# A hybrid attention and expert step on one core: choice rows loaded to 128 partitions, the order of attention rewritten, one expert load held back

## The chip, the cores and the metric

The kernel runs on one core of a Trainium2 chip. A core has a matrix engine (TensorE, PE in the profile; its weight loads are PEld), a vector engine (VectorE, DVE), a scalar engine (ScalarE, ACT), a general engine (GpSimd, POOL), a queue engine that here issues most DMAs (SyncE, SP), and 16 DMA engines. Data are worked on in an on-chip memory of 128 partitions (SBUF); matrix products land in eight banks of an accumulator memory (PSUM). The metric is the device time of one execution in microseconds. The kernel before takes 690.81 us, the median of three runs (689.77 to 691.32).

## The reference

One layer, for a prompt of 512 tokens and 8 sample sequences of 4 new tokens each (544 rows of 1,024 numbers, float32). Attention of two kinds stands side by side, each is gated, and a mixture of experts follows:

```python
h = x @ w_in                                   # rq rk rv rg | mq mk mv | ga gb
o_r = retention(rq, rk * 128**-0.5, rv)        # 4 heads of 128, chunks of 128, decay per head
      # scores = q k^T * decay; cross = (q * exp(log_g * (pos + 1))) @ state
o_r = silu(rg) * group_norm(o_r) * gn_g
o_m = moba(mq, mk, mv)                         # 8 heads of 64, key blocks of 256, top 3, softmax
merged = sigmoid(ga + b) * (o_r @ w_br_ret) + sigmoid(gb + b) * (o_m @ w_br_moba)
x1 = layer_norm(ALPHA * x + merged @ w_out)
# 32 experts in 4 groups: the best group, its best 2 experts, weights e_w
out = sum over the 2 choices of e_w * (silu(x1 @ w_eg) * (x1 @ w_eu)) @ w_ed
y = layer_norm(ALPHA * x1 + out)
```

The sample sequences attend to 256 past keys from a paged pool and go on from a given retention state. Keys, values and retention states are outputs too.

## The kernel before

Each engine runs its own program (`block.sync`, `block.tensor`, `block.scalar`, `block.gpsimd`, `block.vector`), and semaphores tie them together. An engine does its instructions in the order in which they are written. A DMA that SP issues waits for all that stands ahead of it in SP's program.

Matrix products in full float32 precision are made of three products each: of a high and a low part of the weights and of the activations (L707 to L709). Weight tiles arrive in a ring of four (`w_ring`), and VectorE splits them (L1432 takes the high part, L1434 the low one).

The stages are these. *Projection* (to about 196 us): 28 tiles of `w_in`, in the order of the groups MK, RK, RV, RG, MV, MQ, RQ (keys, retention keys, values, gates, values, queries, retention queries). ScalarE copies both sets of queries out of PSUM. GpSimd then multiplies the retention queries by their decay (four products, L1363), and TensorE waits for that with `s_qd`.

*Attention* (196 to 293 us) is one list, `ORDER` (L440), that all engines walk. Its steps are: S, scores of a kind (`moba` p u qb, `samp` g, `ret` h, `skv` g h, `inner`); B, biases; R, the division of probabilities by their sums, which is a scaling on VectorE (L1505); T, transposes of probabilities (TensorE L702, copied out by ScalarE in L1172); O, products (`pv`, `reto`, `rets`, `sampv`, `sel`, `cross`); N, the norm of the retention rows; W, the split of a weight tile; G, a projection of a gate tile. Scores use four PSUM banks in turn, transposes two and products two. SP meanwhile stores the retention states of a head (L570), and it loads the key pages of the second group of samples behind that (L514). After the list TensorE transposes the normed retention rows ("turned rows", L702), ScalarE copies their high parts (L1212), VectorE makes the low parts (L1611), and gate tile 1 comes then.

*Gates, output product, routing* (293 to 523 us). *Experts* (523 to 652 us): the rows of each expert's tokens are gathered by an indirect DMA from GpSimd's queue (`work<-x_rows,idx_i`), and 16 pairs of experts run through eight weight slots that SP fills. When the output rows are ready (`s_y`) SP issues the loads of experts 3 to 7 and of two norm parameters.

*End* (652 to 687 us): each token's two expert rows (its choices) lie in a DRAM table `rows_d`: first choices in rows 0 to 543, second ones in 544 to 1,087. They come back into `picked`, laid out so that partitions 0 to 63 hold the first choices and 64 to 127 the second; a product with a fold matrix (L1098, L1095) adds the two. Then come VectorE's norm statistics (L1887) and scaling, and the store.

```python
for c in range(2):
    rows = rows_d[c * T + t * P:c * T + t * P + r]
    if t < 4:
        sp.dma_start(picked[c * CAP:(c + 1) * CAP, t], rows.rearrange("(g p) n -> p g n", g=2)
                     ).then_inc(s_yg[t], 16)
```

Of the kernel before, what the change touches and what calls it, by code (L numbers as in the profile page):

```python
# [34 lines left out]
P = 128  # L35
# [28 lines left out]
MK, RK, RV, RG, MV, MQ, RQ = range(7)  # L64
# [4 lines left out]
       ("cmask", RH * P), ("qdec", RH * P), ("room", 6 * P), ("kdec", RH * 4), ("sdecay", RH * NS), ("qdec_s", RH * NS), ("kdec_s", RH),  # L69
# [11 lines left out]
def constants():  # L81
# [17 lines left out]
    put("qdec", P, np.tile(np.stack([np.exp(g * (p + 1)) for g in lg], 0)[None], (P, 1, 1)))  # L99
# [49 lines left out]
def hybrid_step(nc, xT_d, x_d, w_tiles, w_out_d, w_router, b_router, b_merge, gn_g, ln1_g, ln1_b, ln2_g, ln2_b,  # L149
# [3 lines left out]
    with ExitStack() as ctx:  # L153
# [49 lines left out]
        oh_lo, oh_hi = under(0, [("slot_in_pair", [P, 2 * TT, P]), ("pair_of_slot", [P, 2 * TT, EVEN])])  # L203
        sel_t, = under(4096, [("selected", [P, TT, NE])])
# [22 lines left out]
        xg = [work[:, 0:1024], work[:, 1024:2048], w_ring[:, 3, :], work[:, 7168:8192]]  # L227
        cst = sb("cst", [P, NCONST])
# [4 lines left out]
        w_hi, w_lo = [w_hi0, w_hi1], [w_lo0, w_lo1]  # L233
# [44 lines left out]
        past_f = sb("past_f", [P, COLS])  # L278
        row_i = sb("row_i", [P, COLS], I32)
        row_o = sb("row_o", [P, 1], I32)  # L280
        earlier = sb("earlier", [P, 2 * P], F32R)
# [40 lines left out]
        s_qd = sem("retention_queries_decayed")  # L322
# [8 lines left out]
        s_rg = sem("rg_gated")  # L331
        dve_c = sem("dve_chain")
# [152 lines left out]
        for _n in range(KD):  # L485
            TILES += [("r", _n)] + ([("a", _n + 2), ("b", _n + 2)] if _n + 2 < KD else [])
        TILE_AT = {"a": [28 + n for n in range(KD)], "b": [36 + 2 * n for n in range(KD)],
                   "r": [37 + 2 * n for n in range(KD)]}
        M_OF = {tile: m for m, tile in enumerate(TILES)}
# [13 lines left out]
        def _(sp):  # L503
# [194 lines left out]
        def _(pe):  # L698
# [58 lines left out]
            def scores(jb):  # L757
# [13 lines left out]
                elif jb[0] == "ret":  # L771
                    h = jb[1]
                    pe.wait_ge(s_qd, 1)
# [103 lines left out]
            def gate(m):  # L877
                kind, n = TILES[m]
                pe.wait_ge(s_spl, m + 1)
                if m < 2:  # L880
                    pe.wait_ge(s_su, nS)
                else:
                    pe.wait_ge(s_cgs, 2 * n - 1 if kind == "a" else 2 * n)
                b = 0 if kind == "a" else 2
                project_split(m % 2, b, 0, xa_hi, xa_lo)
                project_split(m % 2, b + 1, 1, xa_hi, xa_lo).then_inc(s_tile, 1)

            for kind, jb in ORDER:
                if kind == "S":
# [1080 lines left out]
```

## Time and profile before

| what | us |
|---|---|
| median of three runs | 690.81 |
| the profiled execution | 689.35 |
| its span (first to last instruction) | 687.5 |
| TensorE busy, whole span | 610.0 (89%) |
| VectorE, ScalarE, GpSimd busy | 309.6, 143.4, 75.4 |
| data moved | 124.43 MB |

The span is shorter than the execution by 1.85 us. The rows further down come from views of the same execution. A table of stretches has, for each, its start and end, its length, then the busy time of TensorE, its weight loads, VectorE, ScalarE and GpSimd with the number of instructions, then the granted clock of TensorE as a share of full speed (2.4 GHz is 1.00, 1.2 GHz 0.50), the mean share of time in which the 16 DMA engines were busy, and the rate in GB/s. In a timeline a row is a run of like instructions; what stands in brackets is how long the engine had been idle before and what ended that.

### The profile page before, as it was taken

To read this page: it belongs to the slowest core of one execution; us is meant where nothing else is said; L and a number is where in the kernel's file an instruction comes from. 1 tells how busy PE (TensorE), PEld (TensorE's weight loads), DVE (VectorE), ACT (ScalarE), POOL (GpSimd) and SP (SyncE) were. 2 spreads that over 40 slices of the span, in tenths; PEclk is the share of its full clock that TensorE was granted. 3 is DMA by queue.
4 is the path that set the end of the run, shared out by engine and by line. 5 is a ranking of instruction groups with operands and counts; after the bars stand their busy time and mean duration, and the time that the engine had idled before them with its cause. 6 is when DMAs were issued, how large, how long until landed. Compare 5 with 4: busy or idle time off the path is not lost.

```text
span 687.5 us, 10970 instructions
## 1 busy us (share of the span) xinstructions
PE 610.0 (89%) x4390; PEld 502.6 (73%) x4390; DVE 309.6 (45%) x602; ACT 143.4 (21%) x290; POOL 75.4 (11%) x78
## 2 busy tenths in 40 slices
PE   3999999999998798799999999999933999999863
PEld 2999999999975564699999998788732555554410
DVE  6344343444337568734445544464575122222126
ACT  0111011030155255310001112120111232322202
POOL 0101400021052000000000000000003122221114
PEclk9999999999998999989999999999955999999977
DMA  9425322136307435022333312595078799999195
GB/s 355 160 75 173 117 62 92 61 92 210 115 21 219 119 118 185 32 62 92 123 138 128 106 59 92 208 415 209 33 279 315 276 409 417 414 415 384 69 211 178
DMA packets 45977, 124.43 MB, mean 181 GB/s; under 512 B 6289, under 2 KB 19729, under 8 KB 41714
## 3 DMA queue, kind: packets, MB, share of 16 engines
q1 hardware_dynamic: 39888, 112.23, 46.1%
q0 software_dynamic: 4752, 8.93, 3.5%
q10 hardware_dynamic: 1298, 2.73, 1.0%
q8 instruction: 27, 0.44, 0.3%
q14 instruction: 12, 0.10, 0.0%
HBM read 114.62 MB, written 17.43 MB: 192 GB/s over the span
## 4 chain that ended last, share of the span: by engine, by line
PE 75%; DVE 8%; DMA 8%; issue 3%; ACT 3%; SPq 2%; POOLq 0%; DVEq 0%; ACTq 0%
PE ps L709 13%; PE ps L707 13%; PE ps L708 13%; PE ps L1035 6%; PE ps L702 6%; DMA scratch<-experts 3%; PE ps L1050 3%; DMA arena<-token_rows 3%; PE ps L926 2%; PE ps L983 2%; PE ps L928 2%; PE ps L927 2%; PE ps L985 2%; PE ps L984 2%; PE ps L769 1%
## 5 line engine op out<-in xcount | busy, mean ns | idle before, releaser
L707 PE MATMUL ps<-xa_hi,w_hi 128*128 128x272 f32 x704 | 205.8, 292 | 11.4 <-DVE xa_lo L1441 11.4
L709 PE MATMUL ps<-xa_hi,w_lo 128*128 128x272 f32 x704 | 204.4, 290 | 0.0
L708 PE MATMUL ps<-xa_lo,w_hi 128*128 128x272 f32 x704 | 203.8, 290 | 0.0
L707 PEld LDWEIGHTS ps<-xa_hi,w_hi 128*128 128x128 f32 x704 | 133.7, 190 | 12.7 <-issue 10.0
L708 PEld LDWEIGHTS ps<-xa_lo,w_hi 128*128 128x128 f32 x704 | 133.9, 190 | 0.0
L709 PEld LDWEIGHTS ps<-xa_hi,w_lo 128*128 128x128 f32 x704 | 133.6, 190 | 0.0
L1432 DVE CAST w_hi<-w_ring 128x1024 fp32r<-128x1024 f32 x52 | 37.9, 729 | 114.3 <-PE ps L709 85.0
L1434 DVE TENSOR_TENSOR w_lo<-w_ring,w_hi 128x1024 fp32r<-128x1024 f32 x52 | 65.7, 1263 | 1.8
L1035 PE MATMUL ps<-arena,work 128*64 128x256 f32 x384 | 49.7, 394 | 2.9 <-ACT work L1269 2.2
L1374 POOL DMA_INDIRECT work<-x_rows,idx_i x13 | 13.3, 1027 | 343.3 <-DVE idx_i L1814 312.9
L1035 PEld LDWEIGHTS ps<-arena,work 128*64 128x64 f32 x384 | 29.8, 141 | 17.6 <-ACT work L1269 2.9
L1452 DVE COPY arena<-ps 128x512 f32 x20 | 13.8, 690 | 59.8 <-PE ps L702 59.8
L1125 ACT ACTIVATE scratch<-ps 128x544 f32<-128x544 f32 x20 | 12.5, 624 | 125.2 <-PE ps L709 125.2
L926 PE MATMUL ps<-o_parts,w_hi 128*128 128x272 f32 x128 | 36.9, 288 | 1.6 <-DVE scratch L1623 1.6
L928 PE MATMUL ps<-o_parts,w_lo 128*128 128x272 f32 x128 | 36.9, 288 | 0.0
L927 PE MATMUL ps<-o_parts,w_hi 128*128 128x272 f32 x128 | 36.9, 288 | 0.0
L702 PE MATMUL ps<-cst,scratch 128*128 128x128 f32 (+1 forms) x180 | 30.1, 297 | 7.6 <-DVE scratch L1505 3.8
L1848 DVE COPY work<-ps 128x512 f32<-128x512 f32 x31 | 20.0, 686 | 36.5 <-PE ps L1050 36.5
L1204 ACT ACTIVATE scratch<-ps,bm 128x544 f32<-128x544 f32 x16 | 11.5, 716 | 112.7 <-PE ps L709 112.7
L702 PEld LDWEIGHTS ps<-cst,scratch 128*128 128x128 f32 (+1 forms) x180 | 20.7, 144 | 16.1 <-ACT arena L1172 7.7
L702 PEld LDWEIGHTS ps<-cst,work 128*128 128x128 f32 x120 | 14.0, 146 | 24.4 <-issue 24.4
L1842 DVE TENSOR_TENSOR work<-work,ps 128x128 f32<-128x128 f32 x16 | 4.6, 287 | 60.5 <-ACT work L1274 60.5
(263 smaller groups left out, 874.6 us busy)
## 6 DMA issues: line engine op xcount, KB each, us to landing
w_ring<-w_tiles SPq DMA_DIRECT2D x52, 512.0 KB, 3.5
arena<-experts SPq DMA_DIRECT2D x24, 1024.0 KB, 13.9
arena<-experts SPq DMA_DIRECT2D x24, 512.0 KB, 16.9
arena<-kT_pool SPq DMA_DIRECT2D x16, 256.0 KB, 3.1
out<-arena SPq DMA_DIRECT2D x4, 1024.0 KB, 5.4
arena<-v_pool SPq DMA_DIRECT2D x16, 256.0 KB, 2.9
arena<-token_rows SPq DMA_DIRECT2D x8, 512.0 KB, 11.3
cst<-experts SPq DMA_DIRECT2D x3, 1024.0 KB, 23.0
```

The source lines that it names most:

```text
L702: return nc.tensor.transpose(out, in_, ident[0:rows, 0:rows])
L707: mm(out, w_hi[b][:, w], x_hi[:, k_x, cols], start=start, stop=False)
L708: mm(out, w_hi[b][:, w], x_lo[:, k_x, cols], start=False, stop=False)
L709: return mm(out, w_lo[b][:, w], x_hi[:, k_x, cols], start=False, stop=stop)
L926: mm(out, w_hi[m % 2][:, w], o_r[:, hi + k, cols], start=k == 0, stop=False)
L927: mm(out, w_hi[m % 2][:, w], o_r[:, lo + k, cols], start=False, stop=False)
L928: x = mm(out, w_lo[m % 2][:, w], o_r[:, hi + k, cols], start=False, stop=k == 3)
L1035: m = mm(ps[s * CAP:(s + 1) * CAP, 2 + u, 0:2 * P], xgT[:, u, k, s * CAP:(s + 1) * CAP], wgu(slots[s], k), start=k == 0, stop=k == KD - 1)
L1050: m = mm(ps[s * CAP:(s + 1) * CAP, 4 + 2 * u + half, :], hidT[:, u, s * CAP:(s + 1) * CAP], wd(slots[s], half), start=True, stop=True)
L1432: v.tensor_copy(w_hi[b][:], w_ring[:, j, :]).then_inc(s_hi, 1)
L1434: v.tensor_tensor(w_lo[b][:], w_ring[:, j, :], w_hi[b][:].bitcast(F32), ALU.subtract).then_inc(done, 1)
L1848: m = v.tensor_copy(yo[:, u, q * 512:(q + 1) * 512], ps[:, 4 + 2 * u + q, :])
```

## The change

Four parts. (1) The choice rows: where each tile of 128 tokens took a load per choice, of 64 partitions and two rows each, it now takes a load per half tile `g`, which brings both choices of 64 tokens to 128 partitions. The last tile takes one load and not two. (2) The groups of the projection go MK, RK, RV, RG, MV, RQ, MQ; VectorE takes the retention queries out of PSUM and multiplies by the decay as it does so, and GpSimd's four products and the semaphore `s_qd` are gone. (3) `ORDER` is written anew: the transposes of a pair of heads come in halves (`turned_head`) with retention between, the turned rows (X) and gate tile 1 are steps of the list, ScalarE makes the high parts of gate tiles 0 and 1 and scales the retention rows, gate tile 1 has weight buffers of its own. (4) SP waits for the first gather before it issues the load of expert 7 and of the two norm parameters.

The diff, cut to its core:

```diff
-MK, RK, RV, RG, MV, MQ, RQ = range(7)
+MK, RK, RV, RG, MV, RQ, MQ = range(7)
...
+        def turned_head(p, u):
+            return [("T", ("moba", p, u, kb)) for kb in range(4)]
...
-                 + [("R", ("samp", 0))] + turned(0)
-                 + moba(1) + ret(0) + O("pv", 0) + inv(1) + [("T", ("samp", 0))] + O("reto", 0)
-                 + ret(1) + O("sampv", 0) + turned(1) + O("sel", 0) + O("reto", 1)
-                 + moba(2) + ret(2) + O("pv", 1) + [("S", ("samp", 1))] + inv(2) + O("cross", 1)
-                 + O("reto", 2) + ret(3) + [("R", ("samp", 1))] + turned(2) + skv(1) + O("reto", 3)
-                 + moba(3) + O("pv", 2) + [("T", ("samp", 1)), ("N", ("std",)), ("W", (0,))] + inv(3) + O("sampv", 1)
-                 + [("N", ("rows",))] + turned(3) + O("sel", 1) + [("G", (0,))] + O("pv", 3))
+                 + [("R", ("samp", 0))] + turned_head(0, 0) + ret(0) + turned_head(0, 1)
+                 + moba(1) + O("pv", 0) + [("T", ("samp", 0))] + inv(1) + O("reto", 0) + O("sampv", 0) + ret(1)
+                 + turned_head(1, 0) + O("reto", 1) + turned_head(1, 1) + O("sel", 0)
+                 + moba(2) + O("pv", 1) + [("S", ("samp", 1))] + inv(2) + O("cross", 1) + ret(2) + [("R", ("samp", 1))]
+                 + skv(1) + turned_head(2, 0) + O("reto", 2) + turned_head(2, 1)
+                 + moba(3) + ret(3) + O("pv", 2) + [("T", ("samp", 1))] + inv(3) + O("reto", 3)
+                 + [("N", ("std",)), ("W", (0,))] + O("sampv", 1)
+                 + turned(3) + [("N", ("rows",)), ("W", (1,))] + O("sel", 1) + [("G", (0,))]
+                 + [("X", (t,)) for t in range(TT)] + O("pv", 3) + [("G", (1,))])
...
-            for s in range(3, 8):
+            for s in range(3, 7):
                 load_parts(s, experts_d[s])
+            sp.wait_ge(s_gx[0], 16)
+            load_parts(7, experts_d[7])
...
-                for c in range(2):
-                    rows = rows_d[c * T + t * P:c * T + t * P + r]
-                    if t < 4:
-                        sp.dma_start(picked[c * CAP:(c + 1) * CAP, t], rows.rearrange("(g p) n -> p g n", g=2)
-                                     ).then_inc(s_yg[t], 16)
-                    else:
-                        sp.dma_start(x_tm[(c + 1) * NS:(c + 2) * NS, t, :], rows).then_inc(s_yg[t], 16)
+                both = rows_d[0:2 * T].rearrange("(c x) n -> c x n", c=2)[:, t * P:t * P + r]
+                if t < 4:
+                    for g in range(2):
+                        sp.dma_start(picked[:, t, g], both[:, g * CAP:(g + 1) * CAP]).then_inc(s_yg[t], 16)
+                else:
+                    sp.dma_start(x_tm[NS:3 * NS, t, :], both).then_inc(s_yg[t], 16)
...
-                    pe.wait_ge(s_qd, 1)
...
-                if m < 2:
+                if m == 0:
                     pe.wait_ge(s_su, nS)
+                elif m == 1:
+                    pe.wait_ge(s_olo, TT)
...
+            def turn_rows(t):
+                pe.wait_ge(s_gn, t + 1)
+                if t < 2:
+                    pe.wait_ge(s_tu, nT)
+                elif t < 4:
+                    pe.wait_ge(s_su, nS)
+                else:
+                    pe.wait_ge(s_ou, done("sel", 1))
...
+            def high_parts(m):
+                act.wait_ge(s_o, max(done("reto", 3), done("cross", 1)))
+                act.wait_ge(s_s, used(("samp", 1)))
+                act.wait_ge(s_w[m % 4], 16 * (8 + m // 4))
+                A(w_hi[w_buf(m)][:], w_ring[:, m % 4, :], ACT.Identity).then_inc(s_hi, 1)
+
+            def scaled_rows():
+                act.wait_ge(s_gnm, 1)
+                for t in range(4):
+                    for h in range(RH):
+                        o = rk_t[:, t, h * P:(h + 1) * P]
+                        n = 4 * h + t
+                        m = A(o, o, ACT.Identity, scale=gstd[:, n:n + 1], bias=gmv[:, n, 0:1])
+                    m.then_inc(s_nr, 1)
...
-            for h in range(RH):
-                q = fm[:, 4 * FM_OF[RQ] + h, 0:NP].rearrange("p (c n) -> p c n", c=4)
-                m = pv.tensor_tensor(q, q, C("qdec").rearrange("p (h n) -> p h n", h=RH)[:, h:h + 1, :]
-                                     .to_broadcast([P, 4, P]), ALU.mult)
-            m.then_inc(s_qd, 1)
...
+                    h, b = n - 20, 2 * (n % 2)
+                    q, decay = fm[:, 4 * FM_OF[RQ] + h, :], C("qdec")[:, h * HALF:(h + 1) * HALF]
+                    skip = HALF % P
+                    v.tensor_tensor(q[:, 0:HALF], ps[:, b, 0:HALF], decay, ALU.mult)
+                    v.tensor_tensor(q[:, HALF:NP], ps[:, b + 1, 0:NP - HALF], decay[:, skip:skip + NP - HALF], ALU.mult)
+                    v.tensor_copy(q[:, NP:T], ps[:, b + 1, NP - HALF:HALF]).then_inc(s_pev, 1)
...
-                    for h in range(RH):
-                        o = rk_t[:, t, h * P:(h + 1) * P]
-                        n = 4 * h + t
-                        m = v.tensor_scalar(o, o, gmv[:, n, 0:1], gstd[:, n:n + 1], ALU.subtract, ALU.mult)
-                    ch.link(m)
+                    dve.wait_ge(s_nr, t + 1)
...
-                if m == 0:
-                    dve.wait_ge(s_o, max(done("reto", 3), done("cross", 1)))
-                    dve.wait_ge(s_s, used(("samp", 1)))
-                elif m == 1:
+                if m < 2:
+                    dve.wait_ge(s_hi, 28 + m + 1)
+                    v.tensor_tensor(w_lo[w_buf(m)][:], w_ring[:, m % 4, :], w_hi[w_buf(m)][:].bitcast(F32), ALU.subtract
+                                    ).then_inc(s_spl, 1)
```

How the instructions stand in their rows, before and after, at three places. In such a row stand the line, the operation, what is written and read, and its shape.

TensorE, the front of attention, before: new-state scores `skv` (L796), all transposes of the first pair of heads (L702), the scores of the second pair (L769), retention's scores and state products of head 0 (L776, L846), and the first value products (L830).

```order
L796 MATMUL ps<-w_ring,arena 128x512 x4
L702 MATMUL ps<-cst,scratch 128x128 x20
L769 MATMUL ps<-arena 128x128 x2
L769 MATMUL ps<-arena 128x256 x2
L769 MATMUL ps<-arena 128x384 x2
L769 MATMUL ps<-arena 128x512 x2
L776 MATMUL ps<-arena 128x128 x4
L846 MATMUL ps<-arena 128x128 x4
L830 MATMUL ps<-arena 64x512 x2
L830 MATMUL ps<-arena 64x384 x2
```

After (L811, L718, L791, L861, L718, L785, L845 answer to L796, L702, L776, L846, L702, L769, L830):

```order
L811 MATMUL ps<-w_ring,arena 128x512 x4
L718 MATMUL ps<-cst,scratch 128x128 x10
L791 MATMUL ps<-arena 128x128 x4
L861 MATMUL ps<-arena 128x128 x4
L718 MATMUL ps<-cst,scratch 128x128 x10
L785 MATMUL ps<-arena 128x128 x2
L785 MATMUL ps<-arena 128x256 x2
L785 MATMUL ps<-arena 128x384 x2
L785 MATMUL ps<-arena 128x512 x2
L845 MATMUL ps<-arena 64x512 x2
L845 MATMUL ps<-arena 64x384 x2
```

The twenty transposes are now ten and ten, with retention's eight products of head 0 between them, which stood behind the scores.

ScalarE, the end of attention, before: copies of sample values (L1177), the square root of the norm (L1196), copies of transposed probabilities (L1172), high parts of value products (L1189) and of turned rows (L1212), a gate (L1204).

```order
L1177 ACTIVATE arena<-ps 32x128
L1196 ACT_TABLE_LOAD
L1196 ACTIVATE gstd<-gmv,cst 128x17
L1172 ACTIVATE arena<-ps 128x512
L1172 ACTIVATE arena<-ps 128x384
...
L1172 ACTIVATE arena<-ps 128x128
L1193 ACTIVATE o_parts<-arena 128x4x32
L1189 ACTIVATE o_parts<-ps 128x512
L1212 ACTIVATE o_parts<-ps 128x4x128
L1204 ACT_TABLE_LOAD
L1204 ACTIVATE scratch<-ps,bm 128x544
```

After (L1237 the square root, L1202 the high parts of gate tiles 0 and 1, L1191 the copies, L1210 the retention rows' scaling, L1217 the turned rows, L1230 the last value products, L1251 gates):

```order
L1196 ACTIVATE arena<-ps 32x128
L1237 ACT_TABLE_LOAD
L1237 ACTIVATE gstd<-gmv,cst 128x17
L1202 ACTIVATE w_hi<-w_ring 128x1024
L1191 ACTIVATE arena<-ps 128x512
...
L1191 ACTIVATE arena<-ps 128x128
L1210 ACTIVATE arena<-arena,gmv,gstd 128x128 x16
L1202 ACTIVATE w_hi<-w_ring 128x1024
L1234 ACTIVATE o_parts<-arena 128x4x32
L1217 ACTIVATE o_parts<-ps 128x4x128 x4
L1217 ACTIVATE o_parts<-ps 128x4x32
L1230 ACTIVATE o_parts<-ps 128x512
```

The copies left out are the same on both sides. Eighteen instructions of weights and scaling stand in ScalarE's row that were VectorE's, one of them ahead of the copies of the last transposes, and the high part of the last value products is now behind the turned rows.

SP, the end of the program, before: the loads of the choice rows (L681, L684) and the stores.

```order
L675 REGISTER_ALU
L681 DMA arena<-token_rows 64x2x1024 x8
L684 DMA arena<-token_rows 32x1024 x2
L687 DMA out<-arena 128x1024 x4
L689 DMA out<-arena 32x1024
```

After (L698, L700 are the loads):

```order
L692 REGISTER_ALU
L698 DMA arena<-token_rows 128x1x1024 x8
L700 DMA arena<-token_rows 64x1x1024
L703 DMA out<-arena 128x1024 x4
L705 DMA out<-arena 32x1024
```

The loads are eight and one where they were eight and two, and their destination is 128 partitions with one row each, where it was 64 with two. The source of one of them is two runs of 64 rows, one per choice, 544 rows apart.

## Rows read from the trace of the kernel before

**Rows 1.** Busy time by stretch: start:end, length, each engine (instructions), clock, DMA share, GB/s

```profile
16.00:196.60 180.60, 179.04 (x1427) 176.94 (x1427) 71.36 (x94) 22.55 (x33) 19.01 (x18) 1.00 0.35 113
196.60:293.40 96.80, 80.19 (x627) 54.80 (x627) 69.21 (x221) 46.26 (x126) 13.46 (x19) 0.95 0.41 123
293.40:437.40 144.00, 140.71 (x1106) 140.32 (x1106) 66.66 (x77) 20.19 (x26) 0.00 (x0) 0.99 0.28 96
580.00:590.00 10.00, 10.00 (x80) 5.80 (x82) 2.86 (x5) 3.20 (x6) 3.04 (x3) 1.00 1.02 416
655.00:670.00 15.00, 8.31 (x20) 1.70 (x20) 4.13 (x8) 1.44 (x2) 1.42 (x1) 0.66 1.03 226
```

**Rows 2.** What TensorE waited for, 190 to 300: total us, times, longest

```profile
PE ps L702 <- DVE o_parts L1611: 4.3, 2, 3.0
PE ps L702 <- DVE scratch L1505: 3.8, 2, 3.1
PE ps L702 <- ACT arena L1172: 2.9, 10, 0.4
```

**Rows 3.** Busy time and clock of three short stretches

```profile
208.00:216.00 8.00, 7.22 (x31) 5.00 (x32) 6.13 (x18) 3.92 (x11) 2.21 (x4) 0.57 0.78 245
277.40:283.62 6.22, 6.22 (x50) 6.07 (x49) 4.88 (x15) 0.31 (x1) 0.00 (x0) 1.00 0.01 3
293.40:300.95 7.55, 7.55 (x49) 7.55 (x50) 0.65 (x2) 0.58 (x2) 0.00 (x0) 0.77 0.24 72
```

**Rows 4.** Timeline of attention: start, us, instruction [idle before, releaser]

```profile
202.21 4.96 POOL L1363 TENSOR_TENSOR arena<-arena,cst 128x512 f32<-128x512 f32 x4
204.82 3.62 DVE L1505 TENSOR_SCALAR scratch<-scratch,small 128x128 f32<-128x128 f32 x4
208.49 2.81 PE L702 MATMUL ps<-cst,scratch 128*128 128x128 f32 x10 [3.08 <-DVE scratch L1505]
211.46 2.81 PE L702 MATMUL ps<-cst,scratch 128*128 128x128 f32 x10 [0.15 <-ACT arena L1172]
223.36 1.27 DVE L1505 TENSOR_SCALAR scratch<-scratch,small 128x128 f32<-128x128 f32 x4
230.39 0.99 PE L702 MATMUL ps<-cst,scratch 128*128 128x128 f32 x7
234.00 0.71 PE L702 MATMUL ps<-cst,scratch 128*128 128x128 f32 x3 [0.36 <-ACT arena L1172]
285.93 1.09 PE L702 MATMUL ps<-cst,arena 128*128 128x128 f32 x8
290.04 1.94 PE L702 MATMUL ps<-cst,arena 128*128 128x128 f32 x8 [3.02 <-DVE o_parts L1611]
```

**Rows 5.** SP's timeline, and its DMA issues of 231 to 240 with median landing

```profile
231.21 8.88 SPq L514 DMA_DIRECT2D arena<-kT_pool  x8
...
arena<-kT_pool SPq DMA_DIRECT2D x8, 256.0 KB, 3.0
```

**Rows 6.** VectorE by line and shape, 274 to 283: busy us, mean ns

```profile
L1570 DVE TENSOR_SCALAR arena<-arena,gmv,gstd 128x128 f32<-128x128 f32 x16 | 4.5, 343 | 0.0
```

**Rows 7.** First gather in the chain of waits; a gather's issue of 530 to 536

```profile
523.09 5.39 DMA work<-x_rows,idx_i
...
work<-x_rows,idx_i POOLq DMA_INDIRECT x1, 4.2
```

**Rows 8.** The end: chain of waits (first row), timeline

```profile
657.25 17.24 DMA arena<-token_rows
...
660.40 3.68 PE L1098 MATMUL ps<-arena,work 128*64 128x512 f32 x8 [4.61 <-DMA arena<-token_rows]
668.85 1.29 DVE L1887 BATCH_NORM_STATS2 lst<-ps 128x6 f32<-128x512 f32 x2 [1.60 <-PE ps L1098]
671.82 1.29 DVE L1887 BATCH_NORM_STATS2 lst<-ps 128x6 f32<-128x512 f32 x2
677.03 2.92 PE L1095 MATMUL ps<-arena,lg_s 96*32 96x512 f32 x4
```

More of the change, by code:

```diff
@@ L98, in constants @@
     put("cmask", P, np.stack([np.where(p[None, :] >= p[:, None], ks * np.exp(-g * (p[:, None] + 1)), 0) for g in lg], 1))
-    put("qdec", P, np.tile(np.stack([np.exp(g * (p + 1)) for g in lg], 0)[None], (P, 1, 1)))
+    put("qdec", P, np.tile(np.stack([np.exp(g * (np.arange(HALF) % P + 1)) for g in lg], 0)[None], (P, 1, 1)))
     put("kdec", P, np.tile(np.stack([ks * np.exp(g * (P - 1 - p)) for g in lg], 1)[:, :, None], (1, 1, 4)))
@@ L203, in hybrid_step @@
         oh_lo, oh_hi = under(0, [("slot_in_pair", [P, 2 * TT, P]), ("pair_of_slot", [P, 2 * TT, EVEN])])
+        earlier, = under(6912, [("earlier", [P, 2 * P])])
         sel_t, = under(4096, [("selected", [P, TT, NE])])
@@ L884, in gate @@
                 b = 0 if kind == "a" else 2
-                project_split(m % 2, b, 0, xa_hi, xa_lo)
-                project_split(m % 2, b + 1, 1, xa_hi, xa_lo).then_inc(s_tile, 1)
+                project_split(w_buf(m), b, 0, xa_hi, xa_lo)
+                project_split(w_buf(m), b + 1, 1, xa_hi, xa_lo).then_inc(s_tile, 1)
+            def turn_rows(t):
[6 more added lines that the diff above has]
+                    pe.wait_ge(s_ou, done("sel", 1))
+                b = x_bank(t)
+                if t < 4:
+                    for c in range(4):
+                        m = tr(ps[:, b, c * P:(c + 1) * P], rg_t[:, t, c * P:(c + 1) * P], P)
+                else:
+                    m = tr(ps[:, b, 0:P], xs, P)
+                m.then_inc(s_ot, 1)
             for kind, jb in ORDER:
@@ L925, in branches @@
                             out = ps[:, 4 + 2 * br_ + half, 0:HALF]
-                            mm(out, w_hi[m % 2][:, w], o_r[:, hi + k, cols], start=k == 0, stop=False)
-                            mm(out, w_hi[m % 2][:, w], o_r[:, lo + k, cols], start=False, stop=False)
-                            x = mm(out, w_lo[m % 2][:, w], o_r[:, hi + k, cols], start=False, stop=k == 3)
+                            mm(out, w_hi[w_buf(m)][:, w], o_r[:, hi + k, cols], start=k == 0, stop=False)
+                            mm(out, w_hi[w_buf(m)][:, w], o_r[:, lo + k, cols], start=False, stop=False)
+                            x = mm(out, w_lo[w_buf(m)][:, w], o_r[:, hi + k, cols], start=False, stop=k == 3)
                 x.then_inc(s_tile, 1)
-            for m in range(1, 3 * KD):
+            for m in range(2, 3 * KD):
                 if TILES[m][0] == "r":
@@ L1135, in _ @@
             A(rg_t[0:NS, 4, :], rg_t[0:NS, 4, :], ACT.Silu).then_inc(s_sig, 1)
-            for g in (MQ, RQ):
-                for j in range(4):
-                    act.wait_ge(s_proj, 4 * g + j + 1)
-                    A(fm[:, 4 * FM_OF[g] + j, :].rearrange("p (h c) -> p h c", h=2),
-                      ps[:, 2 * (j % 2):2 * (j % 2) + 2, 0:HALF], ACT.Identity,
-                      scale=DH ** -0.5 if g == MQ else 1.0).then_inc(s_pev, 1)
+            act.wait_ge(s_pev, 2 + 4 * MQ)
+            for j in range(4):
+                act.wait_ge(s_proj, 4 * MQ + j + 1)
+                A(fm[:, 4 * FM_OF[MQ] + j, :].rearrange("p (h c) -> p h c", h=2),
+                  ps[:, 2 * (j % 2):2 * (j % 2) + 2, 0:HALF], ACT.Identity, scale=DH ** -0.5).then_inc(s_pev, 1)
             act.wait_ge(s_par, 64)
@@ L1196, in _ @@
                     A(gstd[:], gmv[:, :, 1], ACT.Sqrt, bias=C("eps")).then_inc(s_gsq, 1)
+                elif kind == "W":
+                    high_parts(jb[0])
+                elif kind == "X":
+                    turned_rows(jb[0])
+                elif (kind, jb) == ("N", ("rows",)):
+                    scaled_rows()
             def gate_values(m):
@@ L1205, in gate_values @@
                   bias=bm[:, 8 * u + n:8 * u + n + 1]).then_inc(s_cgs, 1)
-            for t in range(TT):
-                act.wait_ge(s_ot, t + 1)
-                b = t_bank(nT + t)
-                cols = slice(t * P, (t + 1) * P) if t < 4 else slice(NP, T)
-                r = P if t < 4 else NS
-                A(o_r[:, R_HI:R_HI + 4, cols], ps[:, b, 0:4 * r].rearrange("p (c n) -> p c n", c=4), ACT.Identity
-                  ).then_inc(s_otc, 1)
-                if t == 0:
-                    gate_values(0)
-            A(earlier[:], cst[:, CO["before"][0]:CO["before"][0] + 2 * P], ACT.Identity).then_inc(s_tri, 1)
+            gate_values(0)
             def wo_high(k):
@@ L1256, in _ @@
                 m.then_inc(s_x1c, 1)
+            A(earlier[:], cst[:, CO["before"][0]:CO["before"][0] + 2 * P], ACT.Identity).then_inc(s_tri, 1)
             act.wait_ge(s_gexp_i, 1)
@@ L1930 @@
     at = dict(zip((RQ, RK, RV, RG, MQ, MK, MV), range(0, 7 * G, G)))
-    order = [w[:, at[g]:at[g] + G] for g in (MK, RK, RV, RG, MV, MQ, RQ)] + [w[:, 7 * G:7 * G + D]]
+    order = [w[:, at[g]:at[g] + G] for g in (MK, RK, RV, RG, MV, RQ, MQ)] + [w[:, 7 * G:7 * G + D]]
     first = tiles(np.concatenate(order, 1))
```

82 lines of the change are left out of this document (45 added, 37 removed).

## Prediction

> **What bounds the kernel now.** I read the table of stretches first, because a share over the whole span mixes stages. Three stretches matter [rows 1]. Attention runs from 196.60 to 293.40: of its 96.80 us TensorE works 80.19, so 16.6 us of it are waits. Behind it, in the gates, TensorE works 140.71 of 144.00 us: nothing that arrives earlier there shortens it except an earlier start. At the end the choice rows come in: from 655 to 670 the DMA engines are busy all the time (share 1.03) and move 226 GB/s, while the experts' weights run at 416 GB/s at the same share (1.02).
>
> The waits by releaser [rows 2] come second: TensorE's transposes wait 4.3 us for the low parts of the turned rows (VectorE, L1611), 3.8 us for the scaling of the probabilities (VectorE, L1505), and 2.9 us in ten pieces for ScalarE's copies (L1172). Third, the clock [rows 3]: after its waits TensorE was granted 0.57 from 208 to 216 us, and 0.77 in the stretch of gate tile 1, against 1.00 in gate tile 0. The timeline [rows 4] shows why the front waits: the first four scalings take 3.62 us beside GpSimd's four decay products of 4.96 us, and 1.27 us where GpSimd rests.
>
> **Attention, part by part.** Front: the decay of the retention queries leaves GpSimd, so the first scalings run alone until GpSimd starts to mask the next samples, behind the last of the new-state scores at about 205.4. I end all eight scalings near 206.4 and not 208.4; about 1.0 us of the wait of 3.08 stays [rows 4]. VectorE now evacuates the queries with the decay, twelve instructions in the projection, where it works 71.36 of 180.60 us [rows 1]: at nothing there, beside TensorE's own 179.04; were that cover gone, twelve of 0.343 us, the mean of VectorE's scalings of 128 columns [rows 6], would cost 4 us.
>
> Halved transposes: between the halves TensorE has retention's products to do, and so ScalarE's copies (ten waits, 2.9 us [rows 2]) are covered; I leave 1.6 us. The long waits for the turned rows (4.3) fall away, since gate tile 0 runs after their making starts and pv3 stands ahead of tile 1. The rows' scaling, sixteen instructions, 4.5 us busy [rows 6], moves from VectorE to ScalarE, where gate tile 0 (6.22 us [rows 3]) covers it.
>
> What comes in their place, from the new order walked with the durations of before: retention's first score waits 0.6 us for a bank. The second group's sample scores wait for the key pages: SP stands at the store of retention head 1, which is now later (about 228.7), and the eight page loads behind it take 8.88 us to issue and 3.0 to land [rows 5], which makes 240.6 where TensorE is ready at 238.3: 2.3 us. The last new-state score waits 2.1 us behind VectorE's handling of retention head 2. The last transposes wait 1.9 us, because ScalarE has the high part of gate tile 0's weights (1,024 columns) ahead of the copies. The sum of waits is 1.0 + 0.6 + 2.3 + 2.1 + 1.9 + 1.6 = 9.5 us for 16.6: −7.1.
>
> The clock gives some back if the waits ahead are short: the first two sets of transposes took from 208.49 to 214.27, 5.8 us, and two later sets at full clock 230.39 to 234.71, 4.3; the scores behind them some 0.2 more (an estimate from the two clocks); one piece of the turned rows 1.94 and not 1.09 [rows 4]: −1.5 − 0.2 − 0.9 = −2.6. In gate tile 1's stretch 49 products took 7.55 us, in tile 0's 50 took 6.22, so 49 would take 6.1 [rows 3]: −1.45. Attention in all: −7.1 − 2.6 − 1.45 = **−11.2**. Bounds: 0, if new waits take the place of every old one, and −20.7, if all 16.6 and all 4.1 went. My own range is −5 to −15, since each new wait above hangs on a time read to a microsecond.
>
> **Early expert.** The last of the loads issued at the router's end is now held until the first gather lands. That gather took 5.39 us in the chain; one issued when the DMA engines were less busy took 4.2 [rows 7], so TensorE may start 1.1 us earlier. The held loads (one expert of 1.57 MB and two norm rows of 0.52 MB each, 2.6 MB at 416 GB/s = 6.3 us) then meet the refill of the slots: up to 0.6 lost. I take **−0.8**, between −1.2 and +0.6.
>
> **Choice rows.** Before: two loads for each of four tiles, each with 64 partitions, and two for the rest: 4.46 MB. Now each load fills 128 partitions, and its source is led by an index of only 2 (the two choices), then 64 rows, then 1,024 numbers. In the kernel before each of the heavy loads is led by 32 or more on both sides, so no row shows what an index of 2 does. The question is over how many of the 16 engines such a load is dealt. Bounds from rows: if over all at the experts' rate, 4.46 MB / 416 GB/s = 10.7 us; if by the leading index over two, each at the rate of one of sixteen there, 416 / 16 = 26.0 GB/s, so 4.46 MB / 52 GB/s = 85.7 us; and 158 us if each of the two did only the 226 / 16 = 14.1 GB/s of the old loads. 
>
> **Sum.** Span 687.5 + 64.6 − 11.2 − 0.8 = 740.1. The profiled execution lasted 689.35, 1.85 over its span, and the median of the runs lies 1.46 above that: 740.1 + 1.85 + 1.46 = **743**.
>
> **Rivals.** *All sixteen engines at the whole rate* (faster). For it: loads of 128 partitions ran at 416 GB/s, 64-partition ones at 226 [rows 1]. The Trainium skill has this side too: "SBUF — State Buffer", section "Door 1: The DMA port swizzle (why [64,N] ≈ [32,N])" lets 64 partitions reach half of the ports; the trace agrees with 226 against 416, and by that rule alone the rows double in speed. Against it: the leading index of 2. Price: the first tile's megabyte lands at 655.9 + 2.5 = 658.4, its products take 3.68 us, then VectorE sets the pace with 668.85 to 671.82 = 2.97 us a tile, and the fifth tile has, as before from the end of its product (677.03 + 2.92) to the end of the span, 7.5 us [rows 8]: 658.4 + 3.7 + 4 × 2.97 + 7.5 = 681.5, −6.0; 690.8 − 6.0 − 11.2 − 0.8 = **672.8**. It decides if two tiles land within 6 us.
>
> *The rows come at the old rate* (faster): the limit at 655 to 670 was the writing of the rows elsewhere or the source, and not the partitions. Then only attention and the gather count: 690.8 − 12.0 = **678.8**. Against it: the gathers and the experts ran faster.
>
> *Two engines, and attention gives little*: GpSimd and VectorE meet at the front all the same, key pages and the copies take back the rest, as in the lower bound; −2 in place of −11.2: **752.5**. For it: ScalarE takes over some 7 us at the end of attention, and SP's order was left as it was.
>
> **How the numbers follow.** Two engines with attention as summed: 0.75. Two engines and little from attention: 0.10. Whole rate: 0.10. Old rate: 0.04. Something that cancels: 0.01. So slower 0.85, faster 0.14, within 0.2% 0.01; 0.2% is about what a measurement of this kernel can tell from no change. The range comes from the two-engine cases, which hold 0.85: attention from 0 to −15 makes 739 to 754, and a rate of the engines some 20% off on either side (more for an engine that serves alone, less for long waits between its reads) moves 85.7 us by 15 to 21: **720 to 772**. The faster cases lie outside; they hold less than 2 in 10.
>
> **What will show it.** Two engines: the loads of a tile land 20 us apart (1.05 MB at 52 GB/s), the DMA share is about 0.13 and the rate 52 GB/s from 657 to 740, and TensorE waits some 18 us for each tile. Whole rate: share about 1.0 for some 11 us, and VectorE back to back. Attention: gate tile 1's first matmul at about 284 and not 293.43; the first transposes at 206.5 with scalings of less than 0.9 us each; a wait of some 2 us for the second group's key pages; a wait ahead of the last transposes for ScalarE. Gather: 4.2 us and not 5.39. The prediction is wrong if the rows move at more than 100 GB/s, and its smaller terms are wrong if gate tile 1 starts before 279 or after 290.

## The result, and the profile after

The changed kernel takes 746.76 us, the median of four runs (745.67 to 748.46), against 690.37 (689.77 to 691.32) for the kernel before beside it: a ratio of 1.0818, 95% interval 1.0791 to 1.0845. It is slower by 56 us. A profile shows one execution: the one after, 748.46 us, is the slowest of its four, and the one before, 689.35, lies below all four beside it, so a difference of a few us between two profiles can be the executions' own. The span of the profiled execution is 746.6 us, 59.1 more than before.

The stretches of the kernel after, in the columns of [rows 1]; the first is the stretch that answers to 655 to 670 there, the second attention, the others short pieces of it:

```profile
655.00:670.00 15.00, 0.00 (x0) 0.00 (x0) 0.00 (x0) 0.00 (x0) 0.00 (x0) 0.50 0.13 53
196.69:289.05 92.36, 82.25 (x627) 57.29 (x627) 59.18 (x201) 51.35 (x142) 8.85 (x15) 0.93 0.45 129
205.00:216.00 11.00, 8.99 (x62) 5.87 (x56) 10.11 (x32) 5.55 (x20) 3.34 (x5) 1.00 0.87 241
238.00:246.00 8.00, 5.68 (x73) 3.94 (x74) 1.73 (x7) 1.25 (x4) 0.00 (x0) 0.79 0.16 46
268.00:282.00 14.00, 11.82 (x55) 10.40 (x55) 6.23 (x18) 11.30 (x27) 0.00 (x0) 0.63 0.32 108
420.00:440.00 20.00, 16.36 (x92) 14.31 (x91) 10.08 (x12) 5.00 (x6) 0.00 (x0) 0.91 0.52 177
```

In the first no engine works for 15 us, and the DMA engines are busy 13% of the time at 53 GB/s. Thirteen per cent of sixteen engines are the whole time of two; the row gives their mean, not which ones worked. TensorE's timeline at the end:

```profile
671.20 3.49 PE L1118 MATMUL ps<-arena,work 128*64 128x512 f32 x8 [19.84 <-DMA arena<-token_rows]
691.16 3.68 PE L1118 MATMUL ps<-arena,work 128*64 128x512 f32 x8 [16.47 <-DMA arena<-token_rows]
711.11 3.68 PE L1118 MATMUL ps<-arena,work 128*64 128x512 f32 x8 [16.27 <-DMA arena<-token_rows]
731.08 3.68 PE L1118 MATMUL ps<-arena,work 128*64 128x512 f32 x8 [16.29 <-DMA arena<-token_rows]
736.16 3.59 PE L1115 MATMUL ps<-arena,lg_s 96*32 96x512 f32 x4 [1.40 <-DMA arena<-token_rows]
```

The tiles stand 19.96 us apart, and between them TensorE waits for the rows. SP's timeline shows the same from the issuing side: the eight loads, which took 5.21 us to issue before, now take 58.83. In the chain of waits (last row) most of these issues last about 9.8 us, which is what the 0.52 MB of one load take at 53 GB/s (9.9 us).

```profile
648.21 58.83 SPq L698 DMA_DIRECT2D arena<-token_rows  x8
707.08 4.08 SPq L700 DMA_DIRECT2D arena<-token_rows  x1
...
677.61 9.78 SPq L698
```

In attention the waits that answer to [rows 2] are these (190 to 300 us); the waits for turned rows are gone, the one for scalings is 0.7 and not 3.8, and a wait for the key pages stands there that was not there before:

```profile
PE ps L718 <- ACT arena L1191: 4.2, 7, 2.0
PE ps L800 <- DMA arena<-kT_pool: 3.3, 1, 3.3
PE ps L718 <- DVE scratch L1548: 0.7, 1, 0.7
```

And TensorE's timeline where [rows 4] showed it, first transposes, sample scores, last transposes, first products of gate tiles 0 and 1:

```profile
206.26 0.99 PE L718 MATMUL ps<-cst,scratch 128*128 128x128 f32 x7 [0.74 <-DVE scratch L1548]
...
240.32 3.16 PE L800 MATMUL ps<-arena,scratch 128*32 128x256 f32 x32 [3.27 <-DMA arena<-kT_pool]
...
271.09 3.72 PE L718 MATMUL ps<-cst,scratch 128*128 128x128 f32 x13 [2.00 <-ACT arena L1191]
274.60 1.73 PE L889 MATMUL ps<-cst,arena 128*128 128x16 f32 x8
276.17 0.57 PE L723 MATMUL ps<-xa_hi,w_hi 128*128 128x272 f32 x1
...
289.05 0.39 PE L723 MATMUL ps<-xa_hi,w_hi 128*128 128x272 f32 x1
```

The first gather, in the chain of waits, against 5.39 us in [rows 7]:

```profile
519.42 4.16 DMA work<-x_rows,idx_i
```

So the span is made up like this. The gather is issued 3.67 us earlier (523.09 to 519.42): attention's part. From there to the issue of the first choice load are 128.79 us, and were 129.55 (523.09 to 652.64): −0.76, the held expert's part. From that issue to the product of the last tile are 87.95 us (648.21 to 736.16) and were 24.39 (652.64 to 677.03): +63.56. The 10.4 us behind it are as before (10.5). This is the sum of one pair of executions. The first two terms come out differently in others, as the section on the prediction shows.

### The profile page after: what moved, and what is told of

Same layout as the page of the kernel before. It is cut to its first block, busy times and chain, and to the rows that moved or that the text cites. A ratio compares the mean times of both kernels' runs of the same rounds, so it can differ in the third digit from the quotient of the medians.

```text
span 746.6 us, 10971 instructions
## 1 busy us (share of the span) xinstructions
PE 615.4 (82%) x4390; PEld 505.7 (68%) x4390; DVE 304.4 (41%) x597; ACT 148.3 (20%) x304; POOL 70.9 (9%) x74
## 4 chain that ended last, share of the span: by engine, by line
PE 70%; DMA 9%; SPq 9%; DVE 7%; issue 3%; ACT 2%; POOLq 0%; DVEq 0%; ACTq 0%
PE ps L725 12%; PE ps L723 12%; PE ps L724 12%; SPq L698 8%; PE ps L1055 7%; PE ps L718 5%; DMA arena<-token_rows 4%; PE ps L1070 3%; DMA scratch<-experts 3%; PE ps L1003 2%; PE ps L1004 2%; PE ps L1005 2%; PE ps L946 2%; PE ps L948 2%; PE ps L947 2%
## 5 line engine op out<-in xcount | busy, mean ns | idle before, releaser
L723 PEld LDWEIGHTS ps<-xa_hi,w_hi 128*128 128x128 f32 x704 | 134.5, 191 | 12.4 <-issue 10.3
L1118 PE MATMUL ps<-arena,work 128*64 128x512 f32 x32 | 14.5, 1062 | 68.9 <-DMA arena<-token_rows 68.9
L1468 DVE TENSOR_TENSOR w_lo<-w_ring,w_hi 128x1024 fp32r<-128x1024 f32 x50 | 63.2, 1264 | 1.7
L1118 PEld LDWEIGHTS ps<-arena,work 128*64 128x64 f32 x32 | 3.1, 217 | 79.5 <-DMA arena<-token_rows 74.5
L1055 PEld LDWEIGHTS ps<-arena,work 128*64 128x64 f32 x384 | 30.3, 142 | 19.8 <-issue 5.3
L1929 DVE BATCH_NORM_STATS2 lst<-ps 128x6 f32<-128x512 f32 (+1 forms) x10 | 6.5, 687 | 83.5 <-PE ps L1118 81.6
L718 PE MATMUL ps<-cst,scratch 128*128 128x128 f32 (+1 forms) x180 | 28.9, 289 | 5.9 <-ACT arena L1191 4.2
L1251 ACT ACTIVATE scratch<-ps,bm 128x544 f32<-128x544 f32 x16 | 11.5, 717 | 109.4 <-PE ps L725 109.4
```

The costliest lines, as they stand in the source:

```text
L718: return nc.tensor.transpose(out, in_, ident[0:rows, 0:rows])
L723: mm(out, w_hi[b][:, w], x_hi[:, k_x, cols], start=start, stop=False)
L1055: m = mm(ps[s * CAP:(s + 1) * CAP, 2 + u, 0:2 * P], xgT[:, u, k, s * CAP:(s + 1) * CAP], wgu(slots[s], k), start=k == 0, stop=k == KD - 1)
L1468: v.tensor_tensor(w_lo[b][:], w_ring[:, j, :], w_hi[b][:].bitcast(F32), ALU.subtract).then_inc(done, 1)
```

## The experiments

The diffs are shortened to the lines that matter.

**One: the old choice loads in the changed kernel.**

```diff
-both = rows_d[0:2*T].rearrange("(c x) n -> c x n", c=2)[:, t*P:t*P+r]
-for g in range(2): sp.dma_start(picked[:, t, g], both[:, g*CAP:(g+1)*CAP])
+for c in range(2): sp.dma_start(picked[c*CAP:(c+1)*CAP, t], rows.rearrange("(g p) n -> p g n", g=2))
```

> The changed kernel with the choice rows loaded as before (two loads of 64 partitions for each tile). Theory (two engines carry a load that is led by an index of 2): the whole of the loss is in these loads, the rows start some 4.4 us earlier than before and take as long as before, so the span is about 687.5 - 4.4 = 683 and the time about 686. Rival (something else at the end, such as the stores or the clock, makes the end long): over 700.

Measured: 683.66 us, 0.989 of before (0.9851 to 0.9928), span 680.2. Its stretch at the end is at the old rate (218 GB/s; 226 before). The rest of the change makes the kernel faster by some 1%, 8.5 us against the 692.19 beside it; the whole loss is in the choice loads. The theory's 686 was 2.3 us too slow. The rival is out.

```profile
655.00:665.00 10.00, 7.26 (x20) 1.25 (x16) 6.42 (x13) 2.10 (x4) 2.34 (x1) 0.66 1.03 218
```

**Two: the new choice loads alone, in the kernel before** (the same edit the other way round).

> The kernel before with the new choice loads alone. Theory: 690.4 + 64 = about 754, DMA share 0.13 and 53 GB/s in the stretch of the loads. Rival (the loads are slow only behind the new order of expert loads): less than 720.

Measured: 755.05 us, 1.0909 (1.0867 to 1.0951), within about 1 us of the theory's 754, and 62.9 us over the kernel before beside it (692.19). The loss doesn't depend on what else was changed; the rival is out.

```profile
660.00:670.00 10.00, 0.00 (x0) 0.00 (x0) 0.00 (x0) 0.00 (x0) 0.00 (x0) 0.54 0.13 53
```

**Three: the same rows to 128 partitions, the source led by 64.**

```diff
-sp.dma_start(picked[:, t, g], both[:, g*CAP:(g+1)*CAP])                      # c, x, n: led by 2
+sp.dma_start(picked[:, t, g], both[:, g*CAP:(g+1)*CAP].rearrange("c x n -> x c n"))   # led by 64
-put("fold2", P, p[:, None] % CAP == np.arange(CAP)[None, :])
+put("fold2", P, p[:, None] // 2 == np.arange(CAP)[None, :])
```

(and the weights of the choices spread to the same partitions; the fifth tile's rows come again in two loads, as before)

> The changed kernel, and the same rows to the same 128 partitions, but the source led by 64 rows and then the 2 choices, so that a choice's rows lie on every second partition (the fold matrix and the weights' spread follow). Theory: all 16 engines work, each tile's megabyte lands in about 2.5 us (416 GB/s), VectorE sets the pace at the end, time about 680. Rival 1 (a source in two runs is slow as such): stays near 747. Rival 2 (the rows come at the old 226 GB/s whatever the partitions): about 686.

Measured: 675.92 us, 0.9768 (0.9732 to 0.9804). The stretch of the loads, and VectorE behind it:

```profile
655.00:660.00 5.00, 4.03 (x16) 0.82 (x14) 3.38 (x7) 0.59 (x2) 0.00 (x0) 0.78 1.02 415
```

```profile
662.47 1.28 DVE L1940 BATCH_NORM_STATS2 lst<-ps 128x6 f32<-128x512 f32 x2
665.43 1.28 DVE L1940 BATCH_NORM_STATS2 lst<-ps 128x6 f32<-128x512 f32 x2
```

The same bytes from the same two runs of rows to the same number of partitions move at 415 GB/s and not at 53. For these loads only the order of the source's indices differs, and with it which partition a row goes to. The time is 4 us under the theory's 680. Both rivals are out: two runs of rows are not slow as such, and the old 226 GB/s was not the rows' own limit. VectorE now sets the pace with 2.96 us a tile, as the rival "whole rate" of the prediction said.

**Four and five: a leading index of 4, and of 8** (in the changed kernel; runs of 32 and 16 rows).

```diff
-rows_d[0:2*T].rearrange("(c x) n -> c x n", c=2)
+rows_d[0:2*T].rearrange("(c x) n -> c x n", c=4)      # and c=8, with P//4 and P//8 rows of each
```

> The changed kernel with the source of each choice load led by an index of 4, with 32 rows in each run (other rows than the two choices, as many bytes to the same 128 partitions). Theory: four engines, DMA share about 0.25 and 104 GB/s, the eight loads take about 40 us and not 81, time about 706. Rival (two engines whatever the index under 16, or the length of a run decides): 745 or, by longer jumps, more.

> As the run with the index of 4, with an index of 8 and runs of 16 rows. Theory (engines = leading index, 26 GB/s each): share about 0.5, 208 GB/s, the eight loads in about 20 us, time about 685. Rival (the rate is bound by the length of a run or the jumps): as with 4 or slower.

Both bring other rows than the two choices, so only the rate and the time are read from them. Measured: 705.81 us (1.0224, 1.0188 to 1.0259; 706 expected) and 687.87 us (0.9946, 0.9922 to 0.997; 685 expected). The stretches of the loads with 4:

```profile
651.00:661.00 10.00, 1.28 (x4) 0.53 (x6) 0.00 (x0) 0.00 (x0) 0.00 (x0) 0.70 0.26 105
```

and with 8:

```profile
652.00:662.00 10.00, 3.68 (x8) 0.77 (x8) 1.19 (x2) 0.00 (x0) 0.00 (x0) 0.66 0.51 206
```

Indices of 2, 4, 8 and 64 give 53, 105, 206 and 415 GB/s at shares of 0.13, 0.26, 0.51 and 1.02: the rate is 26 GB/s times the index, up to sixteen, and the shares fit as many engines as the index, each busy all the time. Which engines worked no row shows. That the number of engines is the largest up to 16 that divides the slowest index of both sides is what the Trainium skill, "DMA: Bandwidth & Descriptors", section "Why a DMA increments its semaphore by 16 and not by 1", states; the shares agree.

The index and the length of a run of neighbouring rows change together here: 2 with 64 rows, 4 with 32, 8 with 16. That a long run is not slow as such shows in the kernel before: each of its weight tiles is one run of 128 rows, led by 128, with as many bytes as one choice load, and lands in 3.5 us (median).

```profile
w_ring<-w_tiles SPq DMA_DIRECT2D x52, 512.0 KB, 3.5
```

**Six: expert 7 not held** (on the kernel of experiment three).

```diff
-for s in range(3, 7): load_parts(s, experts_d[s])
-sp.wait_ge(s_gx[0], 16); load_parts(7, experts_d[7])
+for s in range(3, 8): load_parts(s, experts_d[s])
```

> The kernel with the source led by 64, and the load of expert 7 no longer held behind the first gather. Theory: the gather lands in about 5.4 us and not 4.2, TensorE starts the experts 1.2 us later, but the refill meets 2.6 MB less and its last load lands about 2 us earlier relative to that, so that the end moves by between -0.5 and +1.0 us. Rival (the hold is worth its 1.2 us to the end): +1.2 us.

Measured: 676.93 us, 0.9789 (0.9747 to 0.983), 1.0 us over three, and not to be told from it by its time: that lies at the upper end of the theory's range and near the rival's 1.2, so the time decides neither. Of the chain of waits, first without the hold, then with it, the gather and the first choice load:

```profile
517.70 5.56 DMA work<-x_rows,idx_i
...
647.12 0.62 SPq L697
```

```profile
518.96 4.17 DMA work<-x_rows,idx_i
...
647.83 0.62 SPq L699
```

The gather lands 1.4 us sooner with the hold. From its issue to the first choice load are 128.87 us with it and 129.42 without: 0.55 of that arrives. Over the profiles of this study the ten with the hold have 127.4 to 129.8 there (mean 128.8), the three without it 129.4 to 129.9 (mean 129.6): the same sign, but within the spread. So the hold brings the gather in sooner; what of that reaches the end is not shown.

**Seven: key pages ahead of the store of retention head 1** (on three).

```diff
-store_head(1)
 sp.wait_ge(s_o, done("sampv", 0))
 key_pages(1)
+store_head(1)
```

> The kernel with the source led by 64, and on SP the key pages of the second group issued ahead of the store of retention head 1. Theory (the wait of 3.2 us for the key pages is SP's order, and it lowers the clock behind it): the pages land near 235.5, the wait goes, gate tile 1 starts 3.2 to 4.5 us earlier, time about 672. Rival (the wait is for the transfer or hides another wait): below 1 us.

> The kernel with the source led by 64 and the key pages first, once more beside the run with the shared rows: about 671, and 2 to 3 us over that run by the theory there, equal to it by the rival.

Measured: 671.38 us, 0.9705 (0.9687 to 0.9722), and the second time, beside experiment ten, 673.27, 0.9748 (0.9725 to 0.977). The wait for the pages is gone from the list, and gate tile 1 starts at 284.36 and not at 288.86, 4.5 us earlier. The first half of the theory held: the wait was SP's order.

```profile
284.36 0.39 PE L726 MATMUL ps<-xa_hi,w_hi 128*128 128x272 f32 x1
```

Attention from its first scores to gate tile 1, in experiment three, in one (the same order, other choice loads) and in seven:

```profile
196.34:288.86 92.52, 83.03 (x628) 58.78 (x628) 59.16 (x201) 51.27 (x142) 8.83 (x15) 0.91 0.43 129
196.18:286.76 90.58, 80.66 (x628) 56.43 (x628) 59.15 (x201) 51.36 (x142) 8.83 (x15) 0.94 0.44 132
197.04:284.36 87.32, 80.47 (x628) 56.14 (x628) 59.17 (x201) 51.33 (x142) 8.85 (x15) 0.94 0.47 137
```

Against three, TensorE's waits (length less busy time) fall from 9.5 to 6.9 us, since 3.2 go and 0.6 for VectorE is new, and its busy time falls by 2.6. The second half of the theory, that the wait lowers the clock behind it, is not shown. Experiment one has the same wait of 3.2 us, but the clock 1.00 in the 8 us behind it, where three has 0.57, and its busy time is nearly that of seven. The edit takes 3 us of waits; the rest of its gain over three is a clock that differs between executions of one order. Against their own kernels before, the times put the gain at 3.9 and 2.3 us (16.3 us saved in three, 20.2 and 18.6 in seven).

**Eight: ScalarE's order at the end of attention** (on three).

```diff
-+ [("N", ("std",)), ("W", (0,))] + O("sampv", 1) + turned(3) + [("N", ("rows",)), ("W", (1,))]
++ [("W", (0,))] + O("sampv", 1) + turned(3) + [("N", ("std",)), ("N", ("rows",)), ("W", (1,))]
```

> The kernel with the source led by 64, with the high part of gate tile 0 ahead of the square root on ScalarE, and the norm's square root and the rows' scaling behind the last transposes. Theory (TensorE's wait of 2.0 us before the last transposes is ScalarE's queue, and the half clock of the 10 us behind it comes from that wait): the wait goes, transposes and gate tile 0 run at 1.00, gate tile 0 ends about 6 us earlier; of this 2 to 3 us are lost to the later scaling of the rows, time about 672. Rival (the clock falls in any case): about 674.

Measured: 674.95 us, 0.9754 (0.9702 to 0.9805): by its time not to be told from three, and nearer to the rival's 674 than to the theory's 672. The profile tells more. The clock, first in three, then here, and TensorE's waits here:

```profile
268.00:290.00 22.00, 19.75 (x118) 17.08 (x118) 10.78 (x25) 15.01 (x35) 0.00 (x0) 0.77 0.27 88
268.00:290.00 22.00, 17.77 (x131) 14.65 (x131) 13.39 (x29) 16.91 (x36) 0.00 (x0) 1.00 0.26 90
```

```profile
PE ps L721 <- DVE arena L1598: 1.3, 1, 1.3
PE ps L721 <- DVE arena L1619: 1.1, 2, 0.9
PE ps L726 <- DVE o_parts L1640: 0.9, 1, 0.9
```

The wait of 2.0 us is gone and the clock is 1.00 where it was 0.77 (268 to 290, experiment three), so the last product of gate tile 0 starts 5.7 us earlier (278.79 against 284.48). This clock does not rest on one execution: all eight profiles with the wait of 2.0 us have 0.77 to 0.80 from 268 to 290, the three without it (experiments eight to ten) 1.00, 0.92 and 1.00. But now TensorE waits 3.3 us for scaled and turned rows, and gate tile 1 starts only 1.7 us earlier (287.18). The mechanism held; more was given back than I had put down.

**Nine: both edits.**

> Both edits of the two runs before. Theory: they add, 668 to 669. Rival (the second takes the gain of the first, since ScalarE's row scaling then bounds): 671 to 672.

Measured: 671.02 us, 0.9695 (0.9673 to 0.9718). The rival held: they don't add. Gate tile 1 starts at 285.43, behind the start of seven. The waits for scaled rows (1.3 and 1.1 us) are those of eight, and behind them the last value products run at about half clock (0.61 from 281.5 to 285.5) and take 3.81 us, where they took 2.38 in eight; this the rival had not named.

```profile
281.69 3.81 PE L848 MATMUL ps<-arena 128*64 128x512 f32 x16
```

**Ten: both edits, and the scaling of the retention rows shared.**

```diff
-for t in range(4):            # ScalarE: all four tiles
+for t in range(2):            # ScalarE: tiles 0 and 1
+for t in range(2, 4): for h in range(RH): v.tensor_scalar(o, o, gstd[...], gmv[...], ALU.mult, ALU.add)   # VectorE
```

> As the run with both edits (key pages first, ScalarE's order at the end of attention), and the scaling of the retention rows shared: tiles 0 and 1 on ScalarE, 2 and 3 on VectorE. Theory (with both edits TensorE waits 2.4 us for scaled rows because ScalarE has all sixteen): those waits go, gate tile 1 starts near 282.5 and not 285.4, time about 2.5 us under the run with both edits, 668 to 669. Rival (VectorE is then late with the low parts of gate tile 1's weights): gate tile 1 at 284 or later, 670 to 671.

Measured: 666.8 us, 0.9659 (0.9635 to 0.9683), against 673.27 of seven beside it, and 1 to 2 us under the theory. Gate tile 1 starts at 281.23, and of the three waits of eight one is gone, one is down from 1.3 to 0.9 us, and the third is 0.9 as there:

```profile
277.68 0.30 PE L721 MATMUL ps<-cst,arena 128*128 128x128 f32 x1 [0.92 <-DVE arena L1598]
...
281.23 0.36 PE L726 MATMUL ps<-xa_hi,w_hi 128*128 128x272 f32 x1 [0.94 <-DVE o_parts L1648]
```

The rival (284 or later) is out. This version is the fastest of all: 3.4% under the kernel before. Of the 6.5 us between it and seven, the start of gate tile 1 accounts for 3.1 (284.35 in the second profile of seven); where the rest comes from is open.

## Why the prediction was right, and where it was not

**Choice rows: right in mechanism and size.** Two engines at 26.0 GB/s were taken; 53 GB/s were found, 26.5 for each of two, and the sum's +64.6 came out as +63.6 (+62.9 by the medians of experiment two). Experiments three to five show that the rate goes with the leading index of the source. The rival "whole rate" is what the same change gives when the source is led by 64: it forecast 2.97 us a tile on VectorE (2.96 measured) and 672.8 in all (675.92 measured). Against the old loads in the same kernel (experiment one) they gain 7.7 us where the rival had put 6.0, while the rest of the change brings 8.5 and not 12.0.
**Early expert: the gather as forecast, its worth not shown.** The gather takes 4.16 us for 5.39, as forecast (4.2). −0.8 was taken and −0.76 found, but that the two meet so closely is luck: experiment six gets 0.55, within the spread of the profiles, and no clear difference in time.

**Attention: the waits were right in sum, the clock was not.** The sum put the waits at 9.5 us for 16.6; they are 92.36 − 82.25 = 10.1, and between 9.5 and 10.1 in all six profiles with this order. The terms err both ways, and that they meet in the sum is luck: key pages 3.27 us for 2.3 (pages at 240.3 for 240.6), ScalarE's copies 2.2 beside the one long wait for 1.6, the last new-state score 0.6 for 2.1, the last transposes 2.00 for 1.9. The front came at the time forecast (first transposes 206.26 for 206.5, the clock 1.00 from 205 to 216, where it had been 0.57 from 208 to 216), but not quite by the way forecast: the second four scalings end at 208.2 and not at 206.4, and the halved transposes need only the first four.

```profile
206.32 1.89 DVE L1548 TENSOR_SCALAR scratch<-scratch,small 128x128 f32<-128x128 f32 x4
```

The step that failed is "The clock gives some back if the waits ahead are short": it counted the clock that the old waits had cost and did not ask what the new ones would cost. In the profile TensorE's busy time in attention rose by 2.1 us (80.19 to 82.25) where 2.6 less was forecast, that is 77.6; the six profiles with this order have 80.6 to 83.0. Two stretches show why. Behind the wait of 2.0 us for ScalarE the clock was 0.63 (268 to 282), and low in every execution that had this wait; experiment eight shows its price, since without the wait gate tile 0 ends 5.7 us earlier. Behind the wait for the key pages it was 0.79, but this differs between executions with one and the same wait. The 8 us behind it, in the kernel after and in experiment one:

```profile
240.32:248.32 8.00, 8.00 (x91) 5.90 (x94) 3.32 (x13) 0.63 (x2) 0.00 (x0) 0.79 0.01 2
239.71:247.71 8.00, 7.37 (x95) 5.33 (x96) 4.85 (x18) 0.63 (x2) 0.00 (x0) 1.00 0.01 2
```

Of seven profiles with this wait (2.9 to 3.3 us) three have 1.00 there, two 0.79 and two 0.57. Gate tile 1 ran at full clock, as forecast, but the 1.45 us put down for it did not arrive in this execution: a later stretch stood at 0.91 (420 to 440), where it was 1.00 before. That too is the execution and not the order (last section).

So in this pair −3.7 came of −11.2, and the forecast of 284 for gate tile 1 was 5 us early. The pair understates the gain. On average the first gather is issued at 518.5 in the six profiles with this order and at 524.1 in the two with the old one: −5.6. By the medians of experiment one all of the change but the choice loads is worth −8.5 us (−10.3 to −5.0), so with the −0.8 of the held expert attention is worth some −7.7, an estimate. That lies within the prediction's own range of −5 to −15 and short of its −11.2.

In the sum, the span came out 6.5 us over the forecast of 740.1: 7.5 from attention, less 1.0 from the rows. The median of the runs lies 1.70 us below the profiled execution (748.46) where the forecast had put it 1.46 above, and so the time itself is only some 3.8 us over the forecast of 743. That this is so little is in part luck: less came of attention, and somewhat less was lost with the rows.

## What to carry to other kernels

Before a DMA is reshaped for more partitions, look at the slowest index of its source (the side that was varied here): an index of 2 there cost more (63 us) than the doubling of partitions could bring (6 to 8). Where two pieces must be joined, let the long index lead and let the consumer's constant matrix undo the order. A new wait of 2 to 3 us on TensorE is to be priced with the slow stretch that may stand behind it: one of 2.0 us cost 5.7 by the end of gate tile 0 here, one of 3 us was followed by a lower clock in four of seven executions and by none in three. Before such a term is read from one pair of profiles, look at a second execution. And of a step that is moved to another engine ask what stands behind it there, since the queue of SP, and then that of ScalarE, took back part of what the new order had gained.

## What the runs showed that I had not expected

The rate for each unit of the leading index is the same, 26 GB/s, with 2, 4, 8 or (at 64) sixteen: if that many DMA engines are at work, none was lifted when the others rested. And the clock behind one and the same wait differs between executions of the same kernel: experiment seven's first profile, then its second, in the stretch behind a wait of 2.1 us at the output product:

```profile
420.00:440.00 20.00, 17.95 (x90) 15.39 (x90) 7.48 (x9) 1.74 (x4) 0.00 (x0) 0.91 0.68 256
```

```profile
420.00:440.00 20.00, 17.95 (x97) 15.50 (x97) 8.88 (x12) 3.24 (x5) 0.00 (x0) 1.00 0.68 256
```

The busy time is the same to the hundredth, but 90 products and not 97 were done in it. The same stretch stands at 0.91 in five of the eleven profiles with the new order and at 1.00 in six. From the start of gate tile 1 to the first gather the five take 230.0 to 230.4 us and the six 227.9 to 228.8, so it is worth some 1.5 us. With it the forecast of −1.45 for gate tile 1 looks different: the two profiles of the old order take 229.7 there, and those of the new one with the full clock come out 0.9 to 1.8 lower. What decides between the two stays open.
